# The dt columns as one 40-column stationary tile, the dt transposes, and the SSD squares added on VectorE

**Trace summary.** How to read it: one execution, slowest core, us unless ns; L and a number is a source line. 1 busy time by engine, 2 the same in 40 slices (tenths; PEclk the granted TensorE clock), 3 DMA queues, 4 the chain that set the end, 5 groups by cost and what they waited for, 6 DMA issues and landing times.

```text
span 1348.5 us, 21792 instructions
## 1 busy us (share of the span) xinstructions
PE 1307.2 (97%) x6226; PEld 1052.8 (78%) x6226; DVE 656.3 (49%) x935; ACT 626.8 (46%) x965; POOL 575.6 (43%) x433
## 2 busy tenths in 40 slices
PE   6999999999999999999999999999999999999995
PEld 4787777777888888888877878777778888888884
DVE  6856557456444203443267556664744431144423
ACT  6432376266666423334363224835576652233433
POOL 3533334153544544544444334242544444444443
PEclk8999999999999999999999999999999999999998
DMA  6322222132333333333322222121323333333333
GB/s 194 92 70 70 58 69 79 48 86 71 113 98 100 99 97 86 93 94 101 102 73 86 79 63 75 51 71 55 110 78 94 101 100 104 100 93 93 94 99 104
DMA packets 65656, 119.47 MB, mean 89 GB/s; under 512 B 7320, under 2 KB 8632, under 8 KB 65464
## 3 DMA queue, kind: packets, MB, share of 16 engines
q1 hardware_dynamic: 65592, 118.64, 31.0%
HBM read 116.12 MB, written 2.49 MB: 88 GB/s over the span
## 4 chain that ended last, share of the span: by engine, by line
PE 82%; DVE 10%; issue 4%; ACT 3%; DVEq 0%; DMA 0%; ACTq 0%; SPq 0%
PE dense L894 73%; PE mix L894 7%; DVE arena L647 2%; DVE h_lo L572 2%; DVE ssq L578 1%; ACT w_hi L382 1%; PE mix L1076 1%; DVE arena L669 0%; DVE arena L840 0%; DVE arena L842 0%; DVE pad L637 0%; DVE arena L644 0%; DVE arena L885 0%; PE mix L993 0%; DVE x L628 0%
## 5 line engine op out<-in xcount | busy, mean ns | idle before, releaser
L323 POOL TENSOR_TENSOR w_lo<-w_raw,w_hi 128x512 fp32r<-128x512 f32 x428 | 575.2, 1361 | 762.7 <-ACT w_hi L382 747.8
L894 PE MATMUL dense<-h_hi,w_hi 128*128 128x512 f32 x1152 | 458.8, 398 | 16.2 <-ACT w_hi L369 6.4
L894 PE MATMUL dense<-h_lo,w_hi 128*128 128x512 f32 x1152 | 450.9, 391 | 0.0
L382 ACT ACTIVATE w_hi<-w_raw 128x512 fp32r<-128x512 f32 x424 | 249.3, 622 | 183.3 <-PE dense L894 181.0
L894 PE MATMUL dense<-h_hi,w_lo 128*128 128x512 f32 x1152 | 310.2, 391 | 0.0
L894 PEld LDWEIGHTS dense<-h_hi,w_hi 128*128 128x128 f32 x1152 | 217.7, 189 | 69.1 <-issue 15.4
L894 PEld LDWEIGHTS dense<-h_lo,w_hi 128*128 128x128 f32 x1152 | 217.9, 189 | 46.9 <-issue 2.7
L894 PEld LDWEIGHTS dense<-h_hi,w_lo 128*128 128x128 f32 x1152 | 217.8, 189 | 45.9
L894 PE MATMUL dense<-m_hi,w_hi 128*128 128x512 f32 x544 | 217.3, 400 | 3.2 <-ACT w_hi L382 2.5
L894 PE MATMUL dense<-m_lo,w_hi 128*128 128x512 f32 x544 | 211.9, 390 | 0.0
L894 PE MATMUL dense<-m_hi,w_lo 128*128 128x512 f32 x544 | 146.8, 389 | 0.0
(11 more groups left out here) (165 smaller groups left out, 1051.8 us busy)
## 6 DMA issues: line engine op xcount, KB each, us to landing
w_raw<-in_w SPq DMA_DIRECT2D x428, 256.0 KB, 2.7
x<-in_xT SPq DMA_DIRECT2D x8, 256.0 KB, 5.1
out_y<-arena SPq DMA_DIRECT2D x8, 256.0 KB, 2.1
consts<-in_consts SPq DMA_DIRECT2D x1, 1283.0 KB
rel_scratch<-arena SPq DMA_DIRECT2D x1, 382.0 KB
bias<-rel_scratch SPq DMA_DIRECT2D x8, 32.0 KB, 2.1
params<-in_params SPq DMA_DIRECT2D x1, 154.5 KB, 2.3
wdt_raw<-in_wdt SPq DMA_DIRECT2D x1, 64.0 KB
```

The costliest lines, as they stand in the source:

```text
L323: nc.gpsimd.tensor_tensor(w_lo[:, s, :], w_raw[:, s, :], w_hi[:, s, :].bitcast(f32), ALU.subtract).then_inc(lo_ready, 1)
L382: nc.scalar.activation(w_hi[:, slot, :], w_raw[:, slot, :], ACT.Copy).then_inc(hi_ready, 1)
L894: return T.matmul(dst, lhsT, rhs, start=start, stop=stop)
```

**Starting point.**

| what | value |
|---|---|
| time, median of 3 (lowest to highest) | 1350.42 us (1347.94 to 1352.53) |
| the profiled execution's own time | 1350.3 us |
| its span in the profile | 1348.5 us |
| TensorE matmul busy | 1307.2 us, 97% |
| TensorE weight load busy | 1052.8 us, 78% |
| VectorE busy | 656.3 us, 49% |
| ScalarE busy | 626.8 us, 46% |
| GpSimd busy | 575.6 us, 43% |
| chain that ended last | PE 82%, DVE 10%, issue 4%, ACT 3% |

**Computes.**

```python
def reference(x, w_in, ...):
    for l in range(DEPTH):                                  # DEPTH = 2
        h = rms_norm(x, norm_mix_g[l])
        aq, ak, av, rq, rk, rv, rg, sz, sxbc, sdt = jnp.split(h @ w_in[l], offs, axis=-1)   # sdt: 8 columns
        ya = swa_sink_attention(aq, ak, av, attn_sinks[l], attn_bias)
        yr = retention(rq, rk, rv, rg, ret_gn_g[l])
        ys = ssd_mixer(sz, sxbc, sdt, ssm_conv_w[l], ssm_conv_b[l], ssm_dt_bias[l],
                       ssm_A_log[l], ssm_D[l], ssm_norm_g[l])
        x = x + jnp.concatenate([ya, yr, ys], axis=-1) @ w_out[l]
        h = rms_norm(x, norm_ffn_g[l])
        x = x + conv_ffn(h, ffn_w_up[l], ffn_conv_w[l], ffn_conv_b[l], ffn_w_down[l])
    return rms_norm(x, final_norm_g)

def ssd_mixer(z, xbc, dt_raw, ...):
    ...
    dt = jax.nn.softplus(dt_raw + dt_bias)
    a_cum = jnp.cumsum(dt * A, axis=2)
    ...
    yg = (y * jax.nn.silu(z)).reshape(Bn, S, S_GROUPS, S_D_INNER // S_GROUPS)   # 2 groups of 256
    yg = yg * lax.rsqrt(jnp.mean(yg * yg, axis=-1, keepdims=True) + EPS)
    return yg.reshape(Bn, S, S_D_INNER) * norm_g
```

**Modification.** The high and low halves of the dt weights become columns 0 to 7 and 32 to 39 of one stationary tile, zero between them, so that each of the eight feature tiles needs two matmuls and not three; the result then stands in two rows of partitions, which VectorE scales and adds. Seven of the eight small products of TOK become transposes. The two tiles of squares of each SSD group are added by VectorE (z_total), once ahead of the eviction of D22 and once in its part of step SN1, and TensorE's SN waits for that sum.

```diff
--- before.py
+++ after.py
@@ -113,7 +113,7 @@
 
 
 ACT_LINKS = 5
-DVE_LINKS = 84
+DVE_LINKS = 86
 
 
 KB = 256
@@ -180,7 +180,8 @@
         w_raw = sb("w_raw", [P, SLOTS, 512])
         w_hi, w_lo = sb("w_hi", [P, SLOTS, 512], f32r), sb("w_lo", [P, SLOTS, 512], f32r)
         wdt_raw = sb("wdt_raw", [P, DEPTH * 64])
-        wdt_hi, wdt_lo = sb("wdt_hi", [P, 64], f32r), sb("wdt_lo", [P, 64], f32r)
+        wdt = sb("wdt", [P, KD, 40], f32r)
+        wdt_hi, wdt_lo = wdt[:, :, 0:8], wdt[:, :, 32:40]
         arena = sb("arena", [P, ARENA])
         rstd, ssq = sb("rstd", [P, S]), sb("ssq", [P, S])
         sq = sb("sq", [P, 2, S])
@@ -252,6 +253,7 @@
         sq_ready, ssq_added, rstd_ready = sem("sq_ready"), sem("ssq_added"), sem("rstd_ready")
         dchain, achain = sem("vector_chain"), sem("scalar_chain")
         wdt_hi_ready, wdt_lo_ready = sem("wdt_hi_ready"), sem("wdt_lo_ready")
+        wdt_zero, z_add = sem("wdt_zero"), sem("z_add")
         conv_summed, conv_done = sem("conv_summed"), sem("conv_done")
         dt_exp, dt_one, dt_ln, dt_done = sem("dt_exp"), sem("dt_one"), sem("dt_ln"), sem("dt_done")
         wdec_in, wdec_exp, cdec_done = sem("wdec_in"), sem("wdec_exp"), sem("cdec_done")
@@ -391,8 +393,8 @@
                 def split_from(dst, src, done):
                     nc.scalar.activation(dst, src, ACT.Copy).then_inc(done, 1)
 
-                nc.scalar.activation(wdt_hi[:, :], wdt_raw[:, bass.ds(l * 64, 64)], ACT.Copy)\
-                    .then_inc(wdt_hi_ready, 1)
+                nc.scalar.activation(wdt_hi, wdt_raw[:, bass.ds(l * 64, 64)].rearrange("p (k c) -> p k c", c=8),
+                                     ACT.Copy).then_inc(wdt_hi_ready, 1)
                 rms(0, "NORM", l)
                 for name in SCHEDULE:
                     step, n = step_of(name)
@@ -562,6 +564,7 @@
             V.memset(rstd[:, 6:7], 0.0).then_inc(evac, 2)
             for i in range(2):
                 link(V.memset(pad[:, i, 0:3], 0.0))
+            V.memset(wdt[:, :, 8:32].bitcast(f32), 0.0).then_inc(wdt_zero, 1)
             dve.wait_ge(relt_mm, 1)
             V.tensor_copy(relt, dense[0][0:8, 0:191]).then_inc(relt_ready, 1)
             dve.wait_ge(p_loaded, 16)
@@ -592,6 +595,11 @@
                                       ident[r, r.start + j:r.start + 8:4].unsqueeze(2).broadcast_to([8, 2, 64]))
                 dve.wait_ge(rstd_ready, l * 2 + 1)
 
+                def z_total(n):
+
+                    dve.wait_ge(z_sq, l * 4 + 2 * n + 2)
+                    V.tensor_tensor(sq[:, 0, :], sq[:, 0, :], sq[:, 1, :], ALU.add).then_inc(z_add, 1)
+
                 def lo_from(dst, src, hi, done):
                     V.tensor_tensor(dst, src, hi.bitcast(f32), ALU.subtract).then_inc(done, 1)
 
@@ -599,12 +607,14 @@
                 V.memset(ak[:, 0:CH], 0.0)
                 V.memset(av[:, 0:CH], 0.0)
                 dve.wait_ge(wdt_hi_ready, l + 1)
-                V.tensor_tensor(wdt_lo[:, :], wdt_raw[:, bass.ds(l * 64, 64)], wdt_hi[:, :].bitcast(f32),
-                                ALU.subtract).then_inc(wdt_lo_ready, 1)
+                V.tensor_tensor(wdt_lo, wdt_raw[:, bass.ds(l * 64, 64)].rearrange("p (k c) -> p k c", c=8),
+                                wdt_hi.bitcast(f32), ALU.subtract).then_inc(wdt_lo_ready, 1)
                 mask = consts["causal"][:, :].unsqueeze(1).broadcast_to([P, 4, P])
                 for name in SCHEDULE:
                     step, n = step_of(name)
                     if step == "D":
+                        if n == U_Z[2]:
+                            z_total(0)
                         dve.wait_ge(run_done, l * N_SEGS + (SEG0 + UNIT_END[n]))
                         d = dense[n % 2]
                         row = pad[:, n % 2, 3:3 + S]
@@ -657,7 +667,9 @@
                             V.tensor_tensor(xs[:, t, :], xs[:, t, :], row, ALU.mult).then_inc(yg_done, 1)
                     elif step == "DT":
                         dve.wait_ge(m_ready[5], ready(name, 0, l))
-                        V.tensor_tensor(dtv, M[5][0:8, :], rstd[0:8, :], ALU.mult).then_inc(m_free[5], 1)
+                        link(V.tensor_tensor(dtv, M[5][0:8, :], rstd[0:8, :], ALU.mult))
+                        link(V.tensor_tensor(dtw, M[5][32:40, :], rstd[32:40, :], ALU.mult))
+                        V.tensor_tensor(dtv, dtv, dtw, ALU.add).then_inc(m_free[5], 1)
                     elif step == "DTB":
                         dve.wait_ge(dt_exp, l + 1)
                         V.tensor_scalar(dtu, dte, 1.0, None, ALU.add).then_inc(dt_one, 1)
@@ -739,6 +751,9 @@
                                 ins = V.scalar_tensor_tensor(c, c, dvec[:, bass.ds(l, 1), t],
                                                              M[4 + g][:, P * j:P * j + P], ALU.mult, ALU.add)
                                 ins.then_inc(y_sum if j == 0 else m_free[4 + g], 1)
+                    elif step == "SN":
+                        if n == 1:
+                            z_total(1)
                     elif step == "SX":
                         dve.wait_ge(grs, l * 2 + n + 1)
                         for t in (2 * n, 2 * n + 1):
@@ -969,19 +984,19 @@
                     elif step == "DT":
                         pe.wait_ge(wdt_lo_ready, l + 1)
                         take(name, 0, l)
+                        pe.wait_ge(wdt_zero, 1)
                         for k in range(KD):
-                            c = slice(8 * k, 8 * k + 8)
-                            mm(M[5][0:8, :], wdt_hi[:, c], h_hi[:, k, :], k == 0, False)
-                            mm(M[5][0:8, :], wdt_hi[:, c], h_lo[:, k, :], False, False)
-                            ins = mm(M[5][0:8, :], wdt_lo[:, c], h_hi[:, k, :], False, k == KD - 1)
+                            mm(M[5][0:40, :], wdt[:, k, :], h_hi[:, k, :], k == 0, False)
+                            ins = mm(M[5][0:40, :], wdt[:, k, :], h_lo[:, k, :], False, k == KD - 1)
                         ins.then_inc(m_ready[5], 1)
                     elif step == "TOK":
                         pe.wait_ge(dt_done, l * NB + NB)
                         take(name, 0, l)
                         for i, src in enumerate((dtv, dte)):
                             for b in range(NB):
-                                ins = mm(M[4][:, 32 * i + 8 * b:32 * i + 8 * b + 8],
-                                         src[:, BLK * b:BLK * b + BLK], ident[0:8, 0:8])
+                                at = M[4][:, 32 * i + 8 * b:32 * i + 8 * b + 8]
+                                op = T.transpose if i or b else mm
+                                ins = op(at, src[:, BLK * b:BLK * b + BLK], ident[0:8, 0:8])
                         ins.then_inc(m_ready[4], 1)
                         pe.wait_ge(m_free[4], ready(name, 0, l) + 1)
                         take(name, 1, l)
@@ -1041,10 +1056,9 @@
                                     if jj == 3:
                                         ins.then_inc(m_ready[4 + g], 1)
                     elif step == "SN":
-                        pe.wait_ge(z_sq, l * 4 + 2 * n + 2)
+                        pe.wait_ge(z_add, l * 2 + n + 1)
                         take(name, 0, l)
-                        mm(M[4][:, :], ones[:, :], sq[:, 0, :], True, False)
-                        mm(M[4][:, :], ones[:, :], sq[:, 1, :], False, True).then_inc(m_ready[4], 1)
+                        mm(M[4][:, :], ones[:, :], sq[:, 0, :]).then_inc(m_ready[4], 1)
                     elif step == "AS":
 
                         pe.wait_ge(evac, l * N_UNITS + U_RK + 2)
```

**Outcome.** The edit cost 1.8% of the run time.

The changed kernel takes 1374.22 us (median of 4 runs, 1372.62 to 1376.43), the kernel before beside it 1351.30 us. The ratio is 1.0179, with a 95% interval of 1.0154 to 1.0205: 22.9 us more. The profiled execution has a span of 1374.7 us against 1348.5, 26.2 us more: it was the slowest of the four (1376.43 us), so what is read from its trace adds up to about 3 us more than the medians do.

What follows compares the result with a forecast made beforehand. TensorE bounds the kernel, with VectorE setting its pace at single points in the mixer stages. Per layer 1.4 + 0.5 - 0.85 - 0.95 + 8.7 - 0.95 - 0.6 + 2 = 9.3 us, twice 18.6: 1369 us, range 1361 to 1377.

Steps and rivals of the forecast that it cites:

- The wait at SN1: At the second group's squares matmul: TensorE would wait about 8.7 us a layer for VectorE's sum, due at about 217.4.
- the shorter matmul over the first group's squares (SN0): At the first group's squares matmul: about half of its time would go, a gain of about 0.95 us a layer.
- the dt chain: VectorE's evictions from the dt stage on: two added 0.67 us operations delay them about 1.4 us; longer idling may add 0.5.
- A small later gap gives back 0.6: Behind the second group's squares matmul and the slow matmuls: a small later gap would return 0.6 us a layer.
- Slow matmuls behind SN1: After the new wait at the second group's squares matmul: slow matmuls would cost about 2 us more a layer.
- The idle time grows to about 6 us: At TensorE's standstill at 66.98 until VectorE evicts: 2.71 us would grow to about 6, so the dt saving is lost.
- The transposes of TOK: At TOK: about half of its 1.95 us would be removed from TensorE, estimated 0.85 us a layer.
- The strongest way to the other side: VectorE reaches the second sum in time, or later gaps swallow the wait: about 1347 us; chance of faster 0.04.

**Why the prediction held, and by how much it was short.**

**The main cause.** The change costs 1.79% because TensorE's matmul over the second group's squares, SN1, now waits for a sum that VectorE takes up only behind the softmax normalisation (AX3) and its part of the attention product behind that (AV2). The wait is 9.5 us in each layer, 19.1 us in all, and the granted clock is 0.50 from 218 to 224 us, behind the first of them. With the 0.68 us addition moved ahead of VectorE's work on the next attention scores (AS3), and all else kept, the wait is gone: from the matmul over the first group's squares (SN0) to the feed-forward loop a layer takes 140.30 us and not 152.73 (141.99 before), and the whole kernel took 1344.88 us, where the kernel before took 1347.69 us beside it. With the sums of squares alone put on VectorE, and nothing else of the change, the kernel took 1365.34 us. With the 40-column dt tile and its two added VectorE operations alone it took 1351.68 us.

**Direction, range and mechanism were right.** Forecast were 1369 us, 1361 to 1377, and a new wait at SN1 as the largest term; measured were 1374.22 us. The forecast loss was 18.6 us, the measured one 22.9 us, and the one trace's 26.2 us. Nearly all terms missed the same way, so the time stayed in the range because the range was wide enough and not because misses cancelled. The terms of the sum for one layer, one by one:

- **The wait at SN1, forecast 8.7 us, measured 9.54 and 9.53.** 8.7 is the distance in the trace of before: AV2 ends at 208.60, and VectorE, done with its part of AV2 at 216.70, could have had the sum at about 217.3. The forecast took this wait and beside it counted the shorter matmul over the first group's squares (SN0) as a gain of 0.95 us. But that saving, measured as 0.86 us, only brings TensorE to SN1 earlier, while VectorE's chain of evictions and softmax keeps its time: from SN0 to the softmax normalisation 19.45 us pass before, in the whole change and with the sums alone. The saving turned into waiting, and with the sums alone, where the dt chain can shift nothing, the wait was 9.56 us too. This double count is a step of the argument that failed, 0.9 us a layer.
- **"A small later gap gives back 0.6": it gave nothing back.** In layer 1 the delay was 12.00 us at the first step behind dense units D25 and D26 (RP0, a matmul of the retention heads) and 11.99 us at the feed-forward loop. The chain of before, as a list of its longest pieces, shows 221.49 us plus 0.87 us and then 223.23 us; what stands between is the fp32 matmul of RP0 (0.86 us), not a gap.
- **Slow matmuls behind SN1, forecast 2 us.** From SN1 to RP0 13.60 us passed before and 15.58 us after, though SN1 itself had lost one of its two matmuls, 0.9 us at the full clock. So they cost about 2.9 us. With the sums alone the same stretch took 14.10 us, which makes 1.4 us.
- **The dt chain (VectorE's two added operations push its next evictions back), forecast 1.4 us later plus 0.5 us of slow matmuls.** Behind the eviction that it waits for, TensorE resumed 1.24 us (layer 1) and 1.47 us (layer 2) later: right. Slow matmuls added 1.31 and 2.60 us up to TOK, the step that turns dt and its sums to token order: the forecast was too low. In layer 2 the kernel before had waited 2.21 us there and run on at the full clock; the changed one waited 3.43 us and then ran at 0.50. The Trainium skill, "TensorE: Matmul & The Clock Gate", Part 1, "What's actually happening", says that the throttled state is the default and that activity releases it; the granted clocks here agree, 0.50 in 68 to 74 us, behind a wait of 3.42 us in layer 1, and 1.00 from 76 us on.
- **"The idle time grows to about 6 us", ahead of the eviction that TensorE waits for: it did not, at that place.** The dt matmuls did save 1.82 us (5.53 us from their first to the next dense unit, now 3.71). The saving was eaten twice. TensorE waited 2.01 us up to 48.21 for ScalarE's copies of weight packs, which stand in ScalarE's order behind the dt exponential and so came 1.24 us later (47.45 against 46.21), and then 3.42 us up to 68.22 instead of 2.71. The two waits together are 5.4 us. The conclusion, no gain from the saved matmuls, held: with the tile alone the ratio to the kernel before was 1.0032.
- **The transposes of TOK, forecast 0.85 us, saved 1.13 us.** Sixteen records became nine, and the delay in layer 1 was 2.55 us ahead of it and 1.42 us behind it. It is on the path, and small.

The strongest way to the other side, that VectorE would have the sum before TensorE needs it, is what the moved addition produced: 1344.88 us against 1347.69 us beside it. The forecast gave that case a gain of about 3 us. The two halved matmuls are in it, 1.7 us a layer behind the start of SN0; whether the whole is a gain stays open, since the dt stage ahead of SN0 took 1.8 us less than before in layer 1 and 2.8 us more in layer 2.

**What to carry to other kernels.**

When work moves from the busiest engine to one with idle time (VectorE here, for the sums of squares), look up in the trace when that engine reaches the place in its own order, not how busy it is: VectorE was 48% busy and still 9.5 us late. Put the moved operation right behind the event that makes its inputs ready, ahead of work for which nobody waits yet. And where TensorE saves time ahead of a wait for another engine that comes no sooner for it, the saving is worth nothing: in the sum, count either the saving with a wait longer by as much, or neither, but never the gain beside the old wait.

**What the runs showed of the hardware.**

That an engine works off its list in order, even with later work ready, is what the whole loss rests on; VectorE's second sum had its inputs at 205.68 us and ran at 217.81, behind the softmax normalisation, though VectorE stood idle for 0.76 us up to 213.09 in between, until ScalarE's exponential was there. The Trainium skill, "TensorE: Matmul & The Clock Gate", "Architectural detail: the array is 16× 32×32, not 1× 128×128", calls VectorE and ScalarE "strict FIFO"; this trace agrees.

Not expected was how unevenly a short wait costs clock. Behind a wait of 1.80 us (second sum moved, layer 1, 65.25 us) the granted clock was 1.00 over the next 4 us; behind 1.78 us (dt tile alone, layer 1, 67.42 us) it was 0.63; behind 2.71 us (before, layer 1) 0.57; behind 2.21 us (before, layer 2) 1.00. And with the sums alone on VectorE it stood at 0.50 from 80 to 83 us, behind the run of tiny matmuls that turns dt to token order and a wait of only 0.39 us, as it did with the dt tile alone in layer 2 from 741 to 744 us. The row of that stretch, sums alone:

```profile
80.00:83.00 3.00, 3.00 (x8) 2.49 (x9) 0.58 (x3) 1.70 (x5) 0.66 (x1) 0.50 0.00 0
```

How much such stretches move a single execution, three kernels show that have the same code up to SN0: from the first dt matmul to SN0 of layer 1 the whole change took 162.21 us, the one with the second sum moved 159.23, the one with SN1 alone as before 160.64. From SN0 to the feed-forward loop both layers of each kernel agree within 0.21 us. A difference of 1 to 3 us is better read from such a stretch, and in both layers, than from one time.
